# Start and filter stage of a conditioned hybrid decoder layer, with a third of w_ada ahead of u, contiguous blocks in HBM, filter units of 1024 tokens and gated x tiles

### Which function is being tuned?

```python
mod = (c @ w_ada + b_ada)[:, None, :]                     # w_ada 1024 x 6144
sh1, sc1, g1, sh2, sc2, g2 = jnp.split(mod, 6, axis=-1)
u = x * (1 + sc1) + sh1
proj = u @ w_in                                           # gb gc hv | z xBC dt, 5648 columns
cv = causal_dwconv3(gc * hv); y_conv = group_rms_norm(gb * cv)
xbc = silu(causal_dwconv4(xbc) + ssm_conv_b)              # 1536 channels: x, B, C
y, state = ssd_chunked(xh, softplus(dt), a, B, C)         # chunks of 128 tokens
y_ssm = group_rms_norm((y + D * xh) * silu(z))
x = layer_norm(alpha * x + (1 + g1) * (concat(y_conv, y_ssm) @ w_out))
v = x * (1 + sc2) + sh2
x = layer_norm(alpha * x + (1 + g2) * (relu(v @ w_up) ** 2 @ w_down))
```

### What was edited?

1. **Layouts.** The host cuts every weight into blocks that lie in HBM as 128 rows of 2048 fp32 values, so each partition's part of a block is one run of 8 KB. x and the prompt output are cut into four tiles of 128 rows by 4096 values, 16 KB runs. The dt weights become 128 runs of 512 B. Bytes are the same.
2. **Order of blocks.** Eight of w_ada, six of xBC (chunks 8 to 11 first), four of wdtx, the other sixteen of w_ada, then conv and on. PE multiplies the last sixteen one in each SSD chunk, into spare columns of bank 1, right after B times C; VectorE adds their bias after CBm; POOL issues one block at the end of each of chunks 0 to 14. The rest of mod's preparation moves behind the SSD stage on VectorE.
3. **x tiles.** Four buffers; tile 0 is issued at once, tiles 1 to 3 when the eighth w_ada block has landed.
4. **u.** ScalarE makes 3 of the 8 feature chunks of each tile and VectorE 5.
5. **Filter units.** A unit is one channel chunk and half the tokens, 1024 in one instruction, on PSUM banks in pairs (three pairs); 24 units, with the first halves of chunks 8 to 11 first. PE runs at most three units ahead of the taps. The decode tokens of all chunks go into bank 7 and are filtered once behind all units.

The core of the diff:

```diff
-        B_ADA = [addblk(w_ada_d, 0, c * 256) for c in range(24)]
-        B_XBC = [addblk(w_in_d, 0, 4096 + c * 256) for c in range(6)]
-        B_DTX = [addblk(wdtx_d, 0, c * 256) for c in range(4)]
+        B_ADA = [addblk(w_ada_d, c) for c in range(8)]
+        B_XBC = {c: addblk(w_in_d, 16 + c) for c in (4, 5, 0, 1, 2, 3)}
+        B_DTX = [addblk(wdtx_d, c) for c in range(4)]
+        B_ADA += [addblk(w_ada_d, c) for c in range(8, 24)]
...
-        xin = [r2f(i * 4096, 4096).rearrange("p (k t) -> p k t", t=512) for i in range(2)]
+        xin = [R2[:, 12304:16400], R1f[:, 0:4096], R1f[:, 4096:8192], R1f[:, 12384:16480]]
+        UNITS = [(kx, h) for h in range(2) for kx in (8, 9, 10, 11)] + [(kx, h) for kx in range(8) for h in range(2)]
...
-                pool.dma_start(out=wslot(b)[:, :, :], in_=blocks[b]).then_inc(d_w[b % NSLOT], 16)
+                pool.dma_start(out=wslot(b)[:].rearrange("p k c -> p (k c)"), in_=blocks[b]).then_inc(d_w[b % NSLOT], 16)
...
 def pe_program(pe):
-            for c in range(48):
+            for c in range(16):
...
+            for u, (kx, h) in enumerate(UNITS):
+                b, cc = B_XBC[kx // 2], kx % 2
+                pe.wait_ge(*loaded(b))
+                for i in range(2):
+                    t = 2 * h + i
+                    if u in (0, 4):
+                        pe.wait_ge(u_act, 3 * (t + 1))
+                        pe.wait_ge(u_dve, 5 * (t + 1))
+                    if u >= 3 and i == 0:
+                        pe.wait_ge(tap, 3 * (u - 3) + 3)
+                    last = mm(pe, pb[2 * (u % 3) + i], [(col(b, kk, cc), Uv[:, kk, t * 512:(t + 1) * 512]) for kk in range(8)])
+                last.then_inc(mm_x, 1)
+                if h == 1:
+                    if u == 4:
+                        pe.wait_ge(us_ok, 2)
+                    mm(pe, pb[7][:, kx * 16:(kx + 1) * 16], [(col(b, kk, cc), Uv[:, kk, T:NTOK]) for kk in range(8)]).then_inc(mm_xs, 1)
...
-                    last.then_inc(p_cb, 1)
+                    b = B_ADA[8 + c]
+                    pe.wait_ge(*loaded(b))
+                    for cc in range(2):
+                        mm(pe, pb[1][:, 384 + cc * 32:384 + cc * 32 + 17], [(col(b, kk, cc), cTb[:, kk, :]) for kk in range(8)]).then_inc(p_cb, 1)
...
 def act_program(act):
+            act.wait_ge(u_act, 12)
+            act.wait_ge(u_dve, 20)
+            for u, (kx, h) in enumerate(UNITS):
+                act.wait_ge(mm_x, u + 1)
+                if earlier(u) is not None:
+                    act.wait_ge(tap, 3 * earlier(u) + 3)
+                    act.wait_ge(pl_t, earlier(u) + 1)
+                A(pre[SLOT[u]][:, 3:1027], PS[:, (u % 3) * 1024:(u % 3 + 1) * 1024]).then_inc(pre_ok, 1)
+                act.wait_ge(pre_ok, u + 1)
+                if h == 1:
+                    act.wait_ge(pl_h, sum(1 for _, g in UNITS[:u + 1] if g == 1))
+                if u >= 2:
+                    act.wait_ge(tap, 3 * (u - 2) + 3)
+                A(ctmp[u % 2][0], pre[SLOT[u]][:, 0:1024], AF.Identity, scale=vecs[:, V_SCW + kx:V_SCW + kx + 1]).then_inc(c0_ok, 1)
+                if u >= 1:
+                    silu_of(u - 1)
+            silu_of(23)
+            act.wait_ge(mm_xs, 12)
+            A(nscs_sb[:, :, :, 2], pb[7][:, 0:192].rearrange("p (k j) -> p k j", j=NS)).then_inc(xsc, 1)
...
 def dve_program(dve):
+            for i in range(4):
+                dve.wait_ge(d_xin[i], 16)
+                for kk in range(3, 8):
+                    ts(Uv[:, kk, i * 512:(i + 1) * 512], xin3[i][:, kk, :], mod[:, 8 + kk, 0:1], mod[:, kk, 0:1], op0=ALU.mult, op1=ALU.add).then_inc(u_dve, 1)
...
+                dve.wait_ge(c0_ok, u + 1)
+                if u >= 2:
+                    dve.wait_ge(silu, u - 1)
+                stt(c1, prb[:, 1:1025], w(1), c0).then_inc(tap, 1)
+                dve.wait_ge(tap, 3 * u + 1)
+                stt(c0, prb[:, 2:1026], w(2), c1).then_inc(tap, 1)
+                dve.wait_ge(tap, 3 * u + 2)
+                stt(c1, PS[:, (u % 3) * 1024:(u % 3 + 1) * 1024], w(3), c0).then_inc(tap, 1)
...
+                    q = 16 + 2 * c
+                    tt(mod[:, q:q + 2, :], pb[1][:, 384:448].rearrange("p (c x) -> p c x", x=32)[:, :, 0:17], bc(vecs[:, V_BADA + q:V_BADA + q + 2].unsqueeze(2), [128, 2, 17]), ALU.add).then_inc(modl, 1)
...
+            dve.wait_ge(modl, 16)
+            ts(mod[:, 32:40, :], mod[:, 32:40, :], 1.0, op0=ALU.add).then_inc(modv, 1)
...
 def pool_program(pool):
-            load_blocks(pool, 0, B_XBC[0] + 5)
+            load_blocks(pool, 0, B_XBC[4] + 5)
...
+            for u, (kx, h) in enumerate(UNITS):
+                if h == 1:
+                    if earlier(u) is not None:
+                        pool.wait_ge(tap, 3 * earlier(u) + 3)
+                    pool.wait_ge(pl_t, first_half(u) + 1)
+                    pool.tensor_copy(out=pre[SLOT[u]][:, 0:3], in_=hist[:, kx, :]).then_inc(pl_h, 1)
+                pool.wait_ge(pre_ok, u + 1)
+                pool.tensor_copy(out=hist[:, kx, :] if h == 0 else nscp_sb[:, kx, :], in_=pre[SLOT[u]][:, 1024:1027]).then_inc(pl_t, 1)
+                if u in (7, 11, 15, 19):
+                    b = B_XBC[4] + 5 + (u - 7) // 4
+                    load_blocks(pool, b, b + 1)
+            load_blocks(pool, B_XBC[4] + 9, B_DTX[3] + 5)
...
+                if c < 15:
+                    b = B_DTX[3] + 5 + c
+                    load_blocks(pool, b, b + 1)
...
 def sp_program(sp):
             for i in range(4):
-                if i >= 2:
-                    sp.wait_ge(u_act, 8 * (i - 1))
-                sp.dma_start(out=xin[i % 2], in_=xTr[:, :, i * 512:(i + 1) * 512]).then_inc(d_xin[i % 2], 16)
+                if i == 1:
+                    sp.wait_ge(*loaded(B_ADA[7]))
+                sp.dma_start(out=xin[i], in_=x_d[i]).then_inc(d_xin[i], 16)
```

246 lines of the change are left out of this document (105 added, 141 removed).

### What did one profiled run look like?

The page is one execution under the profiler, slowest core; times in us unless marked ns, Lnnn a source line. Parts: engine busy times, 40 slices in busy tenths (PEclk is TensorE's granted clock), DMA queues, the critical chain, the costliest instruction groups (busy, mean ns, idle before and its releaser), DMA issues.

```text
span 1904.4 us, 22983 instructions; the slowest of 8 cores (1890.5 to 1904.4 us)
## 1 busy us (share of the span) xinstructions
PE 1245.9 (65%) x7250; PEld 647.4 (34%) x7360; DVE 862.2 (45%) x1380; ACT 617.0 (32%) x1131; POOL 322.1 (17%) x327
## 2 busy tenths in 40 slices
PE   0116762555445544422488776998689999999994
PEld 0112221434334333200133332444334444444443
DVE  0005775444444434366545444245234444444476
ACT  0027664343333433300144343155240210302354
POOL 1210001312122122122100000033120000000044
PEclk9998886777777777655599998998899999999997
DMA  9991115000000000255702222401405232232122
GB/s 191 143 189 19 23 23 74 12 1 1 1 1 1 1 1 1 56 130 123 111 1 34 34 34 32 149 1 34 55 1 67 34 45 34 35 43 34 14 77 101
DMA packets 146533, 93.22 MB, mean 49 GB/s; under 512 B 7280, under 2 KB 134512, under 8 KB 146416
## 3 DMA queue, kind: packets, MB, share of 16 engines
q0 software_dynamic: 94640, 47.22, 21.0%
q1 hardware_dynamic: 34880, 36.14, 6.5%
q10 hardware_dynamic: 16896, 8.39, 1.9%
HBM read 121.15 MB, written 17.82 MB: 73 GB/s over the span
## 4 chain that ended last, share of the span: by engine, by line
PE 43%; DVE 18%; issue 13%; ACT 11%; DMA 9%; POOL 4%; DVEq 1%; ACTq 1%; POOLq 0%; another core or an unknown queue 0%; SPq 0%
PE pb L42 38%; DVE s_R L753 10%; ACT s_R L509 10%; DVE s_R L761 7%; DMA s_wr<-w_ada 6%; PE pb L382 4%; POOL s_R L1145 1%; POOL s_R L1136 1%; ACT s_U L509 1%; DMA s_wr<-w_in 1%; DMA s_R<-xT 1%; PE pb L372 1%; DMA s_wr<-w_up 1%; POOL s_U L1173 1%; DVE s_R L757 1%
## 5 line engine op out<-in xcount | busy, mean ns | idle before, releaser
L42 PE MATMUL pb<-s_R,s_wr 128*128 128x512 bf16 (+2 forms) x2969 | 534.2, 336 | 28.3 <-DMA s_wr<-w_up 14.0
L42 PE MATMUL pb<-s_U,s_wr 128*128 128x512 bf16 (+1 forms) x1481 | 294.7, 351 | 105.3 <-DVE s_R L761 37.6
L42 PEld LDWEIGHTS pb<-s_R,s_wr 128*128 128x128 bf16 x3024 | 255.2, 98 | 305.5 <-issue 36.9
L753 DVE TENSOR_TENSOR s_R<-pb,s_R 128x512 f32<-128x512 f32 (+3 forms) x256 | 187.4, 753 | 281.4 <-ACT s_R L509 149.2
L509 ACT ACTIVATE s_R<-pb 128x512 f32<-128x512 f32 (+4 forms) x278 | 163.7, 596 | 371.0 <-PE pb L382 151.8
L42 PEld LDWEIGHTS pb<-s_U,s_wr 128*128 128x128 bf16 x1504 | 126.9, 102 | 254.8 <-issue 144.3
L761 DVE SCALAR_TENSOR_TENSOR s_R<-s_R,s_vecs 128x512 f32<-128x512 f32 (+2 forms) x208 | 147.6, 710 | 140.3 <-ACT s_R L509 131.2
L761 DVE SCALAR_TENSOR_TENSOR s_R<-pb,s_mod,s_R 128x512 f32<-128x512 f32 (+1 forms) x168 | 120.9, 723 | 176.6 <-PE pb L42 161.5
L509 ACT ACTIVATE s_U<-pb 128x512 f32<-128x512 f32 (+1 forms) x160 | 78.3, 511 | 322.3 <-PE pb L42 318.4
L509 ACT ACTIVATE s_R<-s_R 128x512 f32<-128x512 f32 (+7 forms) x205 | 125.3, 611 | 170.9 <-DVE s_R L753 160.4
L42 PE MATMUL pb<-s_R,s_cst 128*128 128x512 f32 (+3 forms) x212 | 100.7, 622 | 119.7 <-DVE s_R L757 98.2
(11 more groups left out here) (108 smaller groups left out, 940.1 us busy)
## 6 DMA issues: line engine op xcount, KB each, us to landing
s_R<-xT SPq DMA_DIRECT2D x7, 2048.0 KB, 21.2
s_wr<-w_ada POOLq DMA_DIRECT2D x24, 512.0 KB, 18.1
s_wr<-w_in POOLq DMA_DIRECT2D x18, 512.0 KB, 11.3
s_R<-sts SPq DMA_DIRECT2D x32, 256.0 KB, 4.0
nss<-s_R ACTq DMA_DIRECT2D x32, 256.0 KB, 3.6
s_wr<-w_up POOLq DMA_DIRECT2D x16, 512.0 KB, 6.0
...
```

Of the source, the lines that this page charges most:

```text
L42: last = pe.matmul(out, lhsT=l, rhs=m, start=(i == 0), stop=(i == len(pairs) - 1))
L753: return dve.tensor_tensor(out=out, in0=in0, in1=in1, op=op)
```

### What were the times without the change?

| | us |
|---|---|
| median of 2 runs | 1904.97 (1904.17 to 1905.76) |
| profiled execution: its own span, core 2, the slowest of 8 | 1904.4 |
| spans of the other cores in it | 1890.5 to 1901.5 |
| last w_ada block multiplied | 119.8 |
| first copy of the filter stage | 156.0 |
| last tap of the filter stage | 309.2 |
| first SSD instruction to the last z gate | 327.6 to 787 |
| short-conv stage | 938 to 1185 |

### Did it help?

New time over old: 0.9344, so faster.

The changed kernel takes 1779.88 us (median of 2 runs, 1778.37 to 1781.39) against 1904.97: a ratio of 0.9344, 95% interval 0.9317 to 0.9371. Run again beside the experiments it gave 0.9319 (0.9302 to 0.9336), 1778.5 us. The prediction was 1770, range 1748 to 1806. All times and ratios are of runs in the chip's fast state; in its slow state the cores of a die show a lower granted clock, and a run takes some per cent longer.

The account below looks back on a forecast made before the run. No engine bounds the whole: transfers bound the start, the ScalarE-VectorE handshake the filter stage, a four-engine chain SSD. 1904.4 - 125.7 (start and units) - 1.0 (dt) + 4 (SSD) - 12 (waits) = 1769.7, so 1770 us, range 1748 to 1806.

Parts of the forecast that it names:

- Until the last x tile: Start of the kernel: 22.5 MB at 3.31 us each plus 5 us land the last x tile at 80 us, ends 70 and 88.
- 5 us for the start: Start of the kernel: fixed 5 us added to the transfer time of the bytes up to the last x tile.
- the first rival: Weight blocks: long runs bring nothing, blocks stay at 3.77 us, total 1790; chance 0.20, shared with slower units and costlier SSD.
- u and the first tap: From last x tile to filter stage: 4.3 us to the first copy at 84.3, first tap at 86.5.
- The 24 units: Filter stage: VectorE sets the pace at 4.0 us a unit, 96 us for all; last tap at 183.5 against 309.2.
- the second rival: Filter stage: PE at its low clock becomes the bound, 6.9 us a unit, +70, total 1840; chance 0.05.
- dt stage: Behind the filter stage: PE waits for the last tap alone, no longer for ScalarE's decode-tile copy, -1.0 us.
- SSD stage: 16 chunks: the added w_ada products and bias add cost 0.25 us a chunk, +4 us; ends 0 and +12.5.
- Later waits: Short-conv stage and MLP start: PE's 24 us of waits for weights shrink by 12, the middle between 0 and 24.
- The gate: Start: holding x tiles 1 to 3 behind the eighth w_ada block leaves the bytes ahead of the last x tile unchanged.
- the fourth rival: Start: blocks already queued keep half the rate, so x tiles 1 to 3 come no earlier; no chance of its own.
- the third rival: Weight blocks: long runs make blocks slower, 9 us each, +149 us in all, total 1919; chance 0.01.

### Why the prediction held, and where it missed

**Until the last x tile: right in size, in part by luck.** Forecast 80 us; ScalarE's wait for the last tile ended at 83.65 on core 1, 3.3 us ahead of the first copy; with the same 3.3 it is 79.9 as a mean of all eight. But "5 us for the start" hid what happened: cT came 11 us later than before and x tile 0 was asked for at 18.6. "The transfer engines do not go idle" held by their busy share (0.94 or more in every 10 us from 10 to 70), but busy engines moved less. Two errors cancelled. With cT early the last tile is there at 76.5 as a mean, by the same 3.3 ahead of a first copy at 79.9, so the late cT costs 3.3 us; and (76.5 - 5) / 22.5 = 3.18 us per MB, not 3.31, gives 3 us back. Each transfer was costed against bytes, and none of the small ones against their neighbours. The first tap came at 89.3 instead of 86.5 on core 1. Half way between 63 and 80 is 71.5, not 70; only the lower end of the range rests on it.

The Trainium skill, page DMA: Bandwidth & Descriptors, section Queues, rings and completion order, says that a transfer engine goes round the queues that have work, and takes a whole packet from one before it turns to the next. The traces agree with it: the 68 KB of cT take 7.2 us beside blocks in short runs, 7.6 in the experiment with 1 KB, 7.5 in 128 pieces, and 18.2 as 1024 pieces beside blocks in long ones. How large a turn is they don't show. The Trainium skill's rule on line rate from 512 B on, which the prediction weighed (page DMA: Bandwidth & Descriptors, section Specifications), did not hold at 1 KB: 3.77 us per MB there, 2.83 in runs of 8 KB, which is near the 2.93 estimated from the page's 358 GB/s.

So the first rival, that long runs bring nothing, falls: they are worth 11 us here (0.9384 against 0.9319), nearly all of it late, and 22 to 29 in the kernel before. Its other 8 us, at the start, were sized too high: with cT early in both, the first copy comes at 79.9 with long runs and at 83.0 with short ones, 3.1 us apart, and the late cT of the changed kernel takes just these away.

**u and the first tap: right but for a microsecond.** 3.3 us from the last tile to the first copy instead of 4.3; VectorE's five took 2.4, not 3.5 (541 ns each in the new form, under both of the nearest rows).

**The 24 units: right.** 3.97 us against 4.0, copies and scales within 0.02 us, 96.5 us from the first tap to the end of the last against 97. PE's clock stood at 0.94, a little under the forecast 1.0, with pauses of 0.17 to 0.35 us, and PE never set the pace; the second rival falls. How the stage's 54 us divide was not forecast; only the 9 of the width were tested.

**dt stage: missed.** Forecast -1.0, measured +2.0 on the slowest core and +0.4 as a mean of eight (18.9 to 19.3 us). The hand-over is 0.6 us shorter, but PE stops among the wdt products for 2.3 us on this core. Four of the eight cores show it (1.2 to 3.3 us), and four in the repeat (1.8 to 2.8); before, one of eight did (3.8 us), not the one whose rows were read. With units of 512 none of the eight has it, with cT in long runs and no gate all eight. The profile gives no releaser, and what it is stays open.

**SSD stage: +4 forecast, nothing to be shown.** +3.0 on the slowest core, +0.5 as a mean, and leaving the work out gave no less. The term was 0.25 us a chunk for work between two waits on a slack of 0.41; its lower end, 0, was right.

**Later waits: right in size.** -12 forecast; -11.5 over the short-conv, w_out and MLP stages, with +1.4 in the decode stage, which the prediction left alone. The 12 was the middle between bounds of 0 and 24, so that it fits so closely is in part luck.

**The gate: the step beside the sum that failed.** The prediction said that without the gate the sum of bytes would be the same, as "the last x tile still ends the stage", and it put the fourth rival into its sum. Without the gate mod ends the stage instead, with some four ring blocks fewer ahead of it, and the first copy comes 5.3 (cT late) to 5.6 us (cT early) earlier. As the changed kernel has the gate, the forecast did not suffer by it. Blocks at 9 us and more, as in the third rival, did appear there, but only where x shared the engines with them, and those bytes were not lost.

**The sum.** Of the 10 us between 1770 and 1779.9, 6.3 lie in the span (start and first tap 2.4, dt 3.0, SSD -1.0, decode 1.4, later 0.5), the rest between span and run: 3.9 us in these two runs where I had taken 0.6. In the repeat the median (1778.5) and the span (1778.8) are equal, so that part is the scatter of single executions.
